# A streaming encoder layer on eight cores: weights stored by panel, keys stored two pairs at a time, large panels converted in the first dense tile

## The chip, the cores and the metric

The kernel runs on all 8 cores of one Trainium2 chip. Each core computes one prompt sequence of 4096 tokens and one sample group of 64 tokens; the cores exchange nothing. The metric is device microseconds (us) of the slowest core, as the median of several runs.

A core has TensorE (PE in the profile), VectorE (DVE), ScalarE (ACT), GpSimd (POOL) and SyncE (SP), and 16 DMA engines that all queues share. SP and ACT issue the plain transfers (queues q1 and q10 in the profile); POOL issues those that convert float32 to bf16 on the way (q0).

## What is computed

One layer, with its weights shared by a prompt group and a sample group. The reference, cut to the parts that matter:

```python
n = rms_norm(x, g_mix)
u, gate_b, gate_c, cq, ckv_raw, kr_raw, a_conv, a_mla = split_in(n @ w_in)
y_sc, new_buf = short_conv(gate_c * u, conv_buf, w_conv)
y_a = (gate_b * y_sc) @ w_conv_out
q = (rms_norm(cq, g_q) @ w_uq)                  # 16 heads of 64 + 32 (rotary)
ckv = rms_norm(ckv_raw, g_kv); kr = rope(kr_raw, pos)
k, v = mla_keys_values(concat(past_ckv, ckv), concat(past_kr, kr), w_ukv)
o = chunk-causal attention of q over k, v
y_b = o @ w_mla_out
x = x + (sigmoid(a_conv) * y_a + sigmoid(a_mla) * y_b) @ w_mix_out
x = x + memory_attend(rms_norm(x, g_mem_q), mem_k, mem_v, w_qm, w_om)
x = x + square(relu(rms_norm(x, g_mlp) @ w_up)) @ w_down
```

The sample group attends over 1024 cached tokens (`cache_ckv`, `cache_krope`) and its own 64, and over cached memory keys and values.

## The kernel before

The program has two stages. A function `plan()` writes one list of steps by hand-set costs; each engine then walks this list and emits its own part of every step, in that order, so each engine and each queue is strictly in order.

**Projection stage.** The tokens come in tiles `it` = 0 (sample) and 1 to 8 (512 prompt tokens each), in sub-tiles of 128 tokens. Each sub-tile goes through `part_a` (the 800 columns of `w_in` for q, kv and rotary key, `w_insub`), `lat` (norms, on VectorE and GpSimd) and `part_b` (transposes). Four `fill` pieces of the tile before lie between them: two `q_nope`, two `k_pair` (keys of two heads each, 128 x 512), one `q_rope` and one `v_sub`. Their results are stored to HBM scratch: `qscn`, `qscr`, `knsc`, `vsc`. VectorE copies the keys of pair `n` to the buffer `KNP[n % 2]` (line 1463) and waits until the store issued two pairs earlier has landed (`kn_st`); SP issues one store for each pair (line 1790). The q results are already stored two at a time.

Beside this, `side_work` handles the sample group: eight steps `past` (TensorE transposes 128 cached tokens into `ckvT_s` and `Ks`), then for each of the 16 heads `samp_kv`, `samp_s` (which needs `Qs`, loaded by SP in the step `load_qs`) and `samp_o`. Up to four of these come after each sub-tile of tiles 2 to 6. The memory keys of the sample group are transposed in `mem_sample`; `mem_k` and `mem_v` project the prompt's memory. Attention (`att`: scores at line 1102, exp at line 1304, product with V at line 1113) of prompt tile t = 0 already runs in this stage; its loads of one head's K and V (`Kb`, `Vb`) are issued by ACT one head ahead.

**Weights.** The large matrices are cut into 50 panels in order of use: 28 half panels (1024 x 256) and 22 full ones (1024 x 512, for `mx`, `qm`, `om`, `up`, `dn`). `convert(i)` on GpSimd issues one DMA that reads a panel's float32 columns from the weight matrix and writes bf16 to the scratch tensors `wsh` (half) and `wsf` (full), in which each of 128 partitions has its row in one piece. It first waits for conversion i - 8. The planner puts in one conversion for each `PACE1` = 9.0 us of projection work by its own costs, and each `PACE2` = 9.0 us in dense tile 0. That puts conversions 0 to 38 into the projection stage and 11 full panels into the first dense tile. On GpSimd a conversion waits for nothing else, so those that stand in a row are issued in a row.

**Dense stage.** After `stage_end`, where ACT, DVE, POOL and SP wait for all of the first stage, eight tiles of 512 tokens run the remaining layer, with attention steps in between. SP loads the panels from `wsh` and `wsf` into eight slots `wr` (line 1842), once for each tile; in tile 0 each load first waits for its conversion. GpSimd also adds the two branches (`merge`, line 1702, 16 times in tile 0 with the sample group, 8 times in the others) and squares (`up`, line 1709).

## Time and profile before

| | |
|---|---|
| median of 3 runs | 3890.85 us (3890.46 to 3900.82) |
| the profiled execution, own time | 3876.97 us |
| its span (slowest core, 7) | 3874.3 us |
| spans of the 8 cores | 3844.9 to 3874.3 us |
| TensorE busy | 3415.8 us, 88% of the span |
| mean granted TensorE clock | 0.949 on core 7 |
| bytes moved by DMA | 572.17 MB |

How to read it: in the rows below, "idle before" is how long an engine stood before an instruction, and the arrow names what ended that. Granted clock is a share of 2.4 GHz, so 1.00 is the upper level and 0.50 is the lower one (1.2 GHz). DMA share is the mean busy share of the 16 DMA engines.

### The profile page before, as it was taken

The numbers are of one execution on the slowest core, as the hardware profiler recorded it, in microseconds if no ns is written. First come the engines' busy times: TensorE is split into PE (matmuls) and PEld (weight loads), VectorE is DVE, ScalarE is ACT, GpSimd is POOL, SyncE is SP. The second block draws the span as 40 slices with busy tenths as digits, with TensorE's granted clock in tenths as the row PEclk, the third lists the DMA queues.
The fourth block names the chain that finished last, engine by engine and source line by source line (L and its number), as shares of the span: only waits on it lengthen the run. The fifth ranks groups of instructions, "written<-read, shape, count | busy, mean of one in ns | idle before, by whom it ended". The sixth has DMA issues, their size and how long they took to land.

```text
span 3874.3 us, 73337 instructions; the slowest of 8 cores (3844.9 to 3874.3 us)
## 1 busy us (share of the span) xinstructions
PE 3415.8 (88%) x24503; PEld 1744.6 (45%) x24503; DVE 1169.0 (30%) x2184; ACT 1910.2 (49%) x4027; POOL 531.6 (14%) x637
## 2 busy tenths in 40 slices
PE   4757877578899999999999999999999999899988
PEld 2334434234445454544454444445444545454433
DVE  3433543141222422242224222322232132313222
ACT  3434655334645555455545555565445555655231
POOL 2211222101022001100110011002100200020111
PEclk8877888799899999999999999999999999999999
DMA  9965899999334543554345434633453455344323
GB/s 179 153 108 117 173 210 174 176 202 183 106 100 133 178 154 107 149 194 138 106 151 181 149 112 145 197 121 131 163 159 124 135 173 161 107 146 167 125 98 120
DMA packets 287831, 572.17 MB, mean 148 GB/s; under 512 B 34144, under 2 KB 203808, under 8 KB 259816
## 3 DMA queue, kind: packets, MB, share of 16 engines
q1 hardware_dynamic: 125408, 430.83, 34.6%
q0 software_dynamic: 61712, 47.96, 10.6%
q10 hardware_dynamic: 100352, 88.69, 10.1%
q8 instruction: 212, 3.47, 0.4%
q14 instruction: 147, 1.20, 0.1%
HBM read 544.95 MB, written 108.16 MB: 169 GB/s over the span
## 4 chain that ended last, share of the span: by engine, by line
PE 71%; DMA 10%; ACT 7%; issue 5%; DVE 5%; ACTq 2%; SPq 0%; DVEq 0%; POOL 0%; POOLq 0%
PE ps L952 53%; PE ps L1102 11%; PE ps L1113 6%; DMA knsc<-knp 4%; DMA Vb<-vsc 3%; ACT junkC L1203 2%; ACT PT L1304 1%; PE ps L938 1%; DMA Kb<-knsc 1%; DVE XTm L1596 1%; ACTq L1336 1%; DMA xt<-x_p 0%; DMA gkv_b<-g_kv 0%; DVE hid L1616 0%; ACT tmpf L1382 0%
## 5 line engine op out<-in xcount | busy, mean ns | idle before, releaser
L1304 ACT ACTIVATE PT<-ps 128x512 bf16<-128x512 f32 (+3 forms) x2304 | 1181.3, 564 | 818.5 <-PE ps L1113 587.7
L1102 PE MATMUL ps<-Qb,Kb 96*128 96x512 bf16 (+4 forms) x2304 | 821.1, 376 | 122.8 <-ACT PT L1304 89.7
L952 PE MATMUL ps<-wr,hid 128*128 128x512 bf16 x3072 | 717.6, 381 | 5.5 <-DVE hid L1616 2.6
L1113 PEld LDWEIGHTS ps<-Vb,PT 128*128 128x128 bf16 x8448 | 536.4, 100 | 400.6 <-issue 73.2
L1113 PE MATMUL ps<-Vb,PT 128*128 128x65 bf16 x8448 | 640.3, 196 | 35.8 <-DMA Vb<-vsc 34.2
L952 PE MATMUL ps<-nT_p,wr 128*128 128x512 bf16 x2560 | 615.8, 385 | 24.5 <-DMA wr<-wsh 21.8
L952 PE MATMUL ps<-hT_p,wr 128*128 128x512 bf16 x2560 | 591.6, 382 | 3.3 <-DVE hT_p L1608 3.2
L1709 POOL TENSOR_TENSOR hid<-tmpf 128x512 bf16<-128x512 f32 x256 | 265.9, 1039 | 1363.3 <-ACT tmpf L1374 1339.4
L1596 DVE TENSOR_TENSOR XTm<-ps,XTm 128x512 f32<-128x512 f32 x320 | 218.9, 690 | 716.6 <-PE ps L952 716.6
L952 PEld LDWEIGHTS ps<-wr,hid 128*128 128x128 bf16 x3072 | 281.4, 98 | 304.6 <-issue 13.2
L1102 PEld LDWEIGHTS ps<-Qb,Kb 96*128 96x128 bf16 (+1 forms) x2304 | 229.4, 100 | 286.3 <-issue 157.4
L952 PEld LDWEIGHTS ps<-hT_p,wr 128*128 128x128 bf16 x2560 | 238.6, 98 | 265.3 <-issue 12.2
L952 PEld LDWEIGHTS ps<-nT_p,wr 128*128 128x128 bf16 x2560 | 233.0, 99 | 267.7 <-issue 38.9
L1374 ACT ACTIVATE tmpf<-ps 128x512 f32<-128x512 f32 (+1 forms) x288 | 159.6, 557 | 281.4 <-PE ps L952 280.9
L1702 POOL TENSOR_TENSOR hid<-tmpf 128x512 bf16<-128x512 f32 x64 | 81.0, 1265 | 1336.8 <-DVE tmpf L1580 1336.8
L1580 DVE SCALAR_TENSOR_TENSOR tmpf<-tmpf,ps 128x512 f32<-128x512 f32 (+1 forms) x144 | 91.6, 636 | 467.9 <-PE ps L952 459.7
L1203 ACT ACTIVATE junkC<-XTm 128x1024 bf16<-128x1024 f32 x96 | 101.4, 1057 | 177.4 <-DVE XTm L1596 127.4
L1350 ACT ACTIVATE tmpf<-ps 128x512 f32<-128x512 f32 (+1 forms) x144 | 80.1, 556 | 172.0 <-PE ps L952 171.9
L1540 DVE RECIPROCAL RC<-ps 128x4 f32<-128x4 f32 x128 | 22.9, 179 | 359.1 <-PE ps L1113 357.8
L952 PE MATMUL ps<-wT_p,wr 128*128 128x512 bf16 x512 | 121.0, 379 | 1.2 <-DVE wT_p L1574 1.2
L952 PE MATMUL ps<-hid,wr 128*128 128x512 bf16 x512 | 121.6, 380 | 0.0
L952 PE MATMUL ps<-w_insub,nT 128*128 128x288 bf16 (+1 forms) x512 | 114.4, 385 | 6.7 <-DVE cqn L1438 3.7
(192 smaller groups left out, 2546.1 us busy)
## 6 DMA issues: line engine op xcount, KB each, us to landing
wr<-wsf SPq DMA_DIRECT2D x176, 1024.0 KB, 5.3
wr<-wsh SPq DMA_DIRECT2D x224, 512.0 KB, 5.1
xt<-x_p SPq DMA_DIRECT2D x32, 512.0 KB, 11.3
XTm<-x_p SPq DMA_DIRECT2D x32, 512.0 KB, 9.1
y_p<-XTm SPq DMA_DIRECT2D x32, 512.0 KB, 2.7
wsh<-w_in POOLq DMA_DIRECT2D x20, 512.0 KB, 15.6
vsc<-vt SPq DMA_DIRECT2D x8, 1040.0 KB, 10.7
Vb<-vsc ACTq DMA_DIRECT2D x16, 520.0 KB, 6.3
```

The lines of the kernel that those rows point to most:

```text
L938: i = pe.transpose(out, in_, ident[0:n, 0:n])
L952: i = pe.matmul(out, lhsT=lhs(kc), rhs=rhs(kc), start=kc == 0, stop=kc == n - 1)
L1102: pe.matmul(psS[a % 3][:, c0:512], lhsT=Kb[H % 2][0:kk, it['kt'] * 128:(it['kt'] + 1) * 128], rhs=Qb[P % 2][0:kk, H % 2, c0:512], start=Tr ...
L1113: i = pe.matmul(psAcc[H % 2][:, qs * 65:qs * 65 + 65], lhsT=PT[pv % 4][:, qs * 128:(qs + 1) * 128], rhs=Vb[H % 2][:, it['kt'], :], start=i ...
L1203: step2(act.activation(out=junk[0:np_, :], in_=x_ap, func=AF.Square, bias=0.0, scale=1.0 / 32.0, accum_out=STAT[0:np_, c:c + 1]))
L1304: act.activation(out=PT[a % 4][:, c0:512], in_=psS[a % 3][:, c0:512], func=AF.Exp, bias=0.0, scale=ATTN_SCALE).then_inc(p_rdy, 1)
L1350: act.activation(out=TMP[st['m'] % NTMP][:, 0:n], in_=psC[g % NC][:, 0:n], func=AF.Tanh, bias=0.0, scale=0.5).then_inc(c_free[g % NC], 1)
L1374: act.activation(out=TMP[st['m'] % NTMP][:, 0:n], in_=psC[g % NC][:, 0:n], func=AF.Relu, bias=0.0, scale=1.0).then_inc(c_free[g % NC], 1)
L1580: dve.scalar_tensor_tensor(out=th[:, 0:n], in0=th[:, 0:n], scalar=1.0, in1=psC[g % NC][:, 0:n], op0=ALU.add, op1=ALU.mult).then_inc(c_free ...
L1596: dve.tensor_tensor(out=xs, in0=psC[g % NC][0:n, :], in1=xs, op=ALU.add).then_inc(c_free[g % NC], 1)
L1702: pool.tensor_tensor(out=ACTS[p]['mT'][:, st['i'], 0:n], in0=TMP[st['m0'] % NTMP][:, 0:n], in1=TMP[st['m1'] % NTMP][:, 0:n], op=ALU.add).t ...
L1709: pool.tensor_tensor(out=HH[p][st['G'] % 2][:, st['c'], 0:n], in0=rt[:, 0:n], in1=rt[:, 0:n], op=ALU.mult).then_inc(h_rdy, 1)
```

## The change

1. **Panels.** The host hands over each panel as it lies in `wsh` and `wsf` (`wph`, `wpf`), and all the small weights by partition as well. The source of a conversion was 1024 rows of 1 or 2 KB; it is now contiguous. The DMA becomes 16 runs of 16384 elements for a half panel and 32 for a full one.
2. **Keys.** `KNP` holds two pairs in each of two buffers; SP issues one store of 256 KB where it issued two of 128 KB, and VectorE waits for the store of two double pairs earlier.
3. **Conversions.** `PACE1` is 12.4: the projection stage holds conversions 0 to 27 (all half panels), and the first dense tile all 22 full ones.
4. **Sample group.** The cached latents, rotary keys and memory keys come transposed from the host, so `past` and `mem_sample` are gone; their loads write `ckvT_s`, `Ks` and `memKTs` at once.

```diff
--- before.py
+++ after.py
-PACE1 = 9.0
+PACE1 = 12.4
...
-        g0 = None
+        g0 = k0 = None
...
-                put('k_pair', it=it, pr=pr, g=take('g'), n=take('kn'), pb=at['pb'][it, 3])
+                gk = take('g')
+                put('k_pair', it=it, pr=pr, g=gk, g0=k0, n=take('kn'), pb=at['pb'][it, 3])
+                k0 = gk
...
-        put('samp_kv', h=h, g=take('g', 5), pb=at['pb']['past', 7])
+        put('samp_kv', h=h, g=take('g', 5), pb=at['pb'][0, 0])
...
-    def past(t):
-        at['pb']['past', t] = take('g')
-        put('past', t=t, ub=take('ub'), g=at['pb']['past', t])
-        return 0.2
-
     def side_work():
-        for t in range(8):
-            yield past(t)
         for h in range(NH):
...
-                if it == 8 and s == 1:
-                    at['su'] = take('g', 2)
-                    put('mem_sample', g=at['su'])
-                    yield 1.5
...
-    cckv = din("cckv", [PAST, 256]); ckr = din("ckr", [PAST, 32])
-    cmk = din("cmk", [NMEM, D]); cmv = din("cmv", [NMEM, D]); memp = din("memp", [NMEM, D])
+    cckvT_h = din("cckvT_h", [128, 2 * PAST]); ckrT_h = din("ckrT_h", [32, PAST])
...
+    wph = din("wph", [nh, 128, 2048]); wpf = din("wpf", [len(PANELS) - nh, 128, 4096])
+    wsub_h = din("wsub_h", [128, 8 * 800])
...
-            pan_dst[n] = wsh[ih]
+            pan_src[n], pan_dst[n] = wph[ih], wsh[ih]
...
-            pan_dst[n] = wsf[jf]
+            pan_src[n], pan_dst[n] = wpf[jf], wsf[jf]
...
-            KNP = [sa("knp%d" % i, [128, 512], BF16) for i in range(2)]
+            KNP = [sa("knp%d" % i, [128, 2, 512], BF16) for i in range(2)]
...
                 elif k == 'samp_kv':
                     h, g0 = st['h'], st['g']
+                    w.wait_ge(past_ld, 48)
...
-                    w.wait_ge(kn_st[0], 64 * (t + 1))
-                    w.wait_ge(kn_st[1], 64 * (t + 1))
+                    w.wait_ge(kn_st[0], 32 * (t + 1))
+                    w.wait_ge(kn_st[1], 32 * (t + 1))
...
-                    w.wait_ge(kn_st[n % 2], 16 * (n // 2))
-                    dve.tensor_copy(out=KNP[n % 2][:, :], in_=psC[g % NC][:, :]).then_inc(c_free[g % NC], 1)
+                    w.wait_ge(kn_st[n // 2 % 2], 16 * (n // 4))
+                    dve.tensor_copy(out=KNP[n // 2 % 2][:, n % 2, :], in_=psC[g % NC][:, :]).then_inc(c_free[g % NC], 1)
...
-                pool.dma_start(out=pan_dst[n].rearrange("p (kc c) -> p kc c", kc=8),
-                               in_=pan_src(n).rearrange("(kc p) c -> p kc c", p=128)).then_inc(cv_st[i % 8], 16)
+                pool.dma_start(out=pan_dst[n], in_=pan_src[n]).then_inc(cv_st[i % 8], 16)
...
-            w.wait_ge(init_dve, 1)
-            pool.dma_start(out=cckv_bf[:], in_=cckv.rearrange("(t p) c -> p t c", p=128)).then_inc(past_ld, 16)
-            pool.dma_start(out=ckr_pad[:, :, 64:96], in_=ckr.rearrange("(t p) c -> p t c", p=128)).then_inc(past_ld, 16)
+            pool.dma_start(out=ckvT_s[:, :, 0:PAST], in_=cckvT_h.rearrange("p (c t) -> p c t", c=2)).then_inc(past_ld, 16)
+            for i in range(2):
+                pool.dma_start(out=KsB[i][64:96, 0:PAST], in_=ckrT_h).then_inc(past_ld, 16)
...
-                    it, pr, n = st['it'], st['pr'], st['n']
-                    w.wait_ge(*cfree(st['g']))
-                    sp.dma_start(out=knsc[pr][:, (it - 1) * 512:it * 512], in_=KNP[n % 2][:, :]).then_inc(kn_st[n % 2], 16)
+                    it, pr, b = st['it'], st['pr'], st['n'] // 2 % 2
+                    if pr % 2:
+                        w.wait_ge(*cfree(st['g0']))
+                        w.wait_ge(*cfree(st['g']))
+                        sp.dma_start(out=knsc[pr - 1:pr + 1, :, (it - 1) * 512:it * 512].rearrange("c p t -> p c t"),
+                                     in_=KNP[b][:, :, :]).then_inc(kn_st[b], 16)
...
+    def rows(a):
+
+        n, c = a.shape
+        return np.ascontiguousarray(a.reshape(n // 128, 128, c).transpose(1, 0, 2).reshape(128, n // 128 * c))
...
+    def pan(m, i):
+        if m in half_src:
+            src, c0 = half_src[m]
+            return rows(src[:, c0 + 256 * i:c0 + 256 * i + 256])
+        if m == 'dn':
+            return rows(w_down0[1024 * (i // 2):1024 * (i // 2) + 1024, 512 * (i % 2):512 * (i % 2) + 512])
+        return rows(full_src[m][:, 512 * i:512 * i + 512])
+
```

TensorE, projection stage, tile 2, first sub-tile, where the transposes of the cached tokens stood. Before (`cckv_bf`, `ckr_pad` are the cached latents and rotary keys):

```order
L938 MATMUL ps<-ident,xn 128x128 x8
L938 MATMUL ps<-ident,cckv_bf 128x128 x2
L938 MATMUL ps<-ident,ckr_pad 96x128
L938 MATMUL ps<-ident,cckv_bf 128x128 x2
L938 MATMUL ps<-ident,ckr_pad 96x128
L938 MATMUL ps<-ident,cckv_bf 128x128 x2
L938 MATMUL ps<-ident,ckr_pad 96x128
L938 MATMUL ps<-ident,cckv_bf 128x128 x2
L938 MATMUL ps<-ident,ckr_pad 96x128
L952 MATMUL ps<-w_insub,nT 128x512 x8
```

The same place of the changed program (`Qs` are the queries of the sample group):

```order
L909 MATMUL ps<-ident,xn 128x128 x8
L923 MATMUL ps<-ckvT_s,w_uk_sb 64x512 x4
L923 MATMUL ps<-ckvT_s,w_uk_sb 64x64 x2
L990 MATMUL ps<-w_uv_sb,ckvT_s 128x64 x16
L990 MATMUL ps<-w_uv_sb,ckvT_s 64x64 x2
L1002 MATMUL ps<-Qs,Ks 128x64 x8
L1006 MATMUL ps<-Qs,Ks 64x64
L923 MATMUL ps<-ckvT_s,w_uk_sb 64x512 x4
L923 MATMUL ps<-ckvT_s,w_uk_sb 64x64 x2
L990 MATMUL ps<-w_uv_sb,ckvT_s 128x64 x16
```

The first heads of the sample group moved two sub-tiles forward, and with them the first use of `Qs`.

GpSimd, end of the projection stage and start of dense tile 0. Before (`hid` and `mT_s` are written by the merges, `t_` and `qr` belong to `q_rope`):

```order
L1675 TENSOR_TENSOR t_<-t_,rfs 128x512
L1679 TENSOR_TENSOR qr<-t_ 128x512
L1635 DMA wsf<-w_down 1024x1x512 x2
L1635 DMA wsf<-w_up 1024x1x512 x2
L1635 DMA wsf<-w_down 1024x1x512 x2
L1635 DMA wsf<-w_up 1024x1x512 x2
L1702 TENSOR_TENSOR hid<-tmpf 128x512
L1702 TENSOR_TENSOR mT_s<-tmpf 128x64
L1635 DMA wsf<-w_down 1024x1x512
L1702 TENSOR_TENSOR hid<-tmpf 128x512
```

After:

```order
L1610 TENSOR_TENSOR t_<-t_,rfs 128x512
L1614 TENSOR_TENSOR qr<-t_ 128x512
L1571 DMA wsf<-wpf 32x16384 x7
L1635 TENSOR_TENSOR hid<-tmpf 128x512
L1635 TENSOR_TENSOR mT_s<-tmpf 128x64
L1571 DMA wsf<-wpf 32x16384
L1635 TENSOR_TENSOR hid<-tmpf 128x512
L1635 TENSOR_TENSOR mT_s<-tmpf 128x64
L1635 TENSOR_TENSOR hid<-tmpf 128x512
L1571 DMA wsf<-wpf 32x16384
```

And behind the last merge of that tile, where no conversion stood before:

```order
L1635 TENSOR_TENSOR hid<-tmpf 128x512
L1635 TENSOR_TENSOR mT_s<-tmpf 128x64
L1571 DMA wsf<-wpf 32x16384 x7
L1642 TENSOR_TENSOR hid<-tmpf 128x512
L1571 DMA wsf<-wpf 32x16384
```

Seven full panels now stand in a row at the start of the tile, six singly between its merges, seven in a row behind the last merge and two between the squares.

## Rows read from the trace of the kernel before

**Rows 1.** The page: busy tenths of TensorE in 40 equal slices of the span.
```profile
PE   4757877578899999999999999999999999899988
```

**Rows 2.** Stretches: us, busy of each engine (instructions), clock, DMA share, GB/s.
```profile
420.00:530.00 110.00, 91.82 (x723) 50.78 (x722) 60.48 (x128) 70.81 (x182) 34.57 (x57) 0.95 0.91 189
530.00:757.00 227.00, 155.26 (x1049) 79.59 (x1046) 74.61 (x154) 101.82 (x229) 46.75 (x61) 0.84 1.04 183
757.00:776.00 19.00, 0.64 (x2) 0.29 (x3) 0.36 (x3) 0.00 (x0) 6.00 (x7) 0.56 0.99 187
776.00:900.00 124.00, 93.13 (x794) 48.86 (x793) 46.47 (x131) 42.45 (x91) 2.42 (x3) 0.90 1.01 194
900.00:1190.00 290.00, 264.85 (x2279) 142.23 (x2278) 66.93 (x127) 156.12 (x360) 45.10 (x65) 0.95 0.48 126
1190.00:1600.00 410.00, 390.43 (x2852) 198.79 (x2851) 117.09 (x200) 217.61 (x443) 45.52 (x48) 0.99 0.46 145
```

**Rows 3.** Waits, 0 to 775: engine, line, releaser: us in total, times, longest.
```profile
DVE knp L1463 <- DMA knsc<-knp: 89.4, 18, 11.0
...
PE ps L952 <- DVE knp L1463: 59.9, 16, 8.8
```

**Rows 4.** Timeline, 530 to 555: start, us, engine, line, operation, idle before.
```profile
531.20 0.42 SPq L1790 DMA_DIRECT2D knsc<-knp  x1
...
553.43 0.69 DVE L1463 CAST knp<-ps 128x512 bf16<-128x512 f32 x1 [8.95 <-DMA knsc<-knp]
...
554.27 1.86 PE L952 MATMUL ps<-cqnT,w_uqr_sb 128*128 128x512 bf16 x4 [7.89 <-DVE knp L1463]
```

**Rows 5.** Waits of TensorE, 180 to 360.
```profile
PE ps L1102 <- DMA Kb<-knsc: 25.8, 8, 9.2
...
PE ps L1113 <- DMA Vb<-vsc: 9.1, 4, 3.4
```

**Rows 6.** DMA queues, 0:30, 180:360, 757:900: packets, MB, share of 16 engines.
```profile
q0 software_dynamic: 1546, 2.38, 58.1%
...
q0 software_dynamic: 9341, 4.71, 24.9%
...
q0 software_dynamic: 8186, 8.26, 50.0%
```

**Rows 7.** Timeline, 96 to 101: the second group of four past steps.
```profile
96.13 0.28 PE L938 MATMUL ps<-ident,cckv_bf 128*128 128x128 bf16 x2
...
98.41 1.23 DVE L1424 TENSOR_TENSOR nT<-ps,gcols 128x1024 bf16<-128x1024 bf16 x1
...
100.77 4.41 PE L952 MATMUL ps<-w_insub,nT 128*128 128x512 bf16 x16 [0.23 <-DVE Ks L1486]
```

**Rows 8.** Timeline of SP, 79 to 91, and from the view of Qs its landing.
```profile
79.36 0.81 SPq L1786 DMA_DIRECT2D qsr_s<-qr  x1
89.98 0.65 SPq L1802 DMA_DIRECT2D Qs<-qsn_s  x1
...
DMA to landing us min/median/max: 3.2/3.5/3.8
```

**Rows 9.** Chain that ended last, 757:900: start us, us, what.
```profile
759.33 15.69 DMA wr<-wsh
...
782.55 27.22 DMA Vb<-vsc
```

**Rows 10.** Waits of TensorE, 757 to 900.
```profile
PE ps L952 <- DMA wr<-wsh: 21.8, 2, 20.1
PE ps L1113 <- DMA Vb<-vsc: 18.9, 3, 9.1
...
PE ps L1102 <- DMA Kb<-knsc: 2.0, 1, 2.0
```

**Rows 11.** Timeline, 663 and 706: the second load for mem_v, and mem_v.
```profile
663.64 1.16 POOL L1694 DMA_DIRECT2D wm<-w_vm  x1 [2.72 <-PE ps L952]
...
706.08 8.06 PE L952 MATMUL ps<-wm,nT 128*128 128x512 bf16 x32
```

More of the change, by code:

```diff
@@ L674, in build_program @@
     x_p = din("x_p", [T, D]); x_s = din("x_s", [TS, D])
[L675 to L679 removed]
+    cckvT_h = din("cckvT_h", [128, 2 * PAST]); ckrT_h = din("ckrT_h", [32, PAST])
+    cmkT_h = din("cmkT_h", [128, 8 * NMEM]); cmv = din("cmv", [NMEM, D]); memp = din("memp", [NMEM, D])
+    nh = sum(1 for n in PANELS if n[0] in HALF)
+    wph = din("wph", [nh, 128, 2048]); wpf = din("wpf", [len(PANELS) - nh, 128, 4096])
+    wsub_h = din("wsub_h", [128, 8 * 800])
+    g_q = din("g_q", [512]); w_uqn = din("w_uqn", [128, 4 * 1024])
+    w_uqr = din("w_uqr", [128, 4 * 512])
     g_kv = din("g_kv", [256])
[L681 to L684 removed]
+    w_uk = din("w_uk", [128, 2 * 1024]); w_uv = din("w_uv", [128, 2 * 1024])
+    w_km = din("w_km", [2, 128, 8 * 512]); w_vm = din("w_vm", [2, 128, 8 * 512]); g_final = din("g_final", [D])
     identf = din("identf", [128, 128])
@@ L736, in build_program @@
     pb_sub = {st['i']: st for st in steps if st['k'] == 'part_b'}
-    pb_past = [st for st in steps if st['k'] == 'past'][-1]['g']
     ot_g = {st['P']: st['g'] for st in steps if st['k'] == 'ot'}
@@ L1005, in _ @@
                               lambda kc: w_uv_sb[:, kc, hf * 512:(hf + 1) * 512], 2)
-                elif k == 'past':
-                    t, g = st['t'], st['g']
-                    w.wait_ge(past_ld, 32)
-                    pb = bank(g)[:, :].bitcast(BF16)
-                    for c in range(2):
-                        tr(pb[:, c * 128:(c + 1) * 128], cckv_bf[:, t, c * 128:(c + 1) * 128], 128)
-                    tr(pb[0:96, 256:384], ckr_pad[:, t, :], 128, c_full[g % NC])
                 elif k == 'samp_kv':
                     h, g0 = st['h'], st['g']
+                    w.wait_ge(past_ld, 48)
                     w.wait_ge(*cfree(st['pb']))
@@ L1062, in _ @@
                            c_full[g % NC] if c == 7 else None)
-                elif k == 'mem_sample':
-                    w.wait_ge(cmk_ld, 16)
-                    for s in range(2):
-                        g = st['g'] + s
-                        pb = bank(g)[:, :].bitcast(BF16)
-                        for c in range(8):
-                            tr(pb[:, c * 128:(c + 1) * 128], mb[:, s, c * 128:(c + 1) * 128], 128,
-                               c_full[g % NC] if c == 7 else None)
                 elif k in ('mem_k', 'mem_v'):
@@ L1257, in _ @@
                              in_=psC[f % NC][:, :].rearrange("p (h d) -> p h d", d=64)).then_inc(c_free[f % NC], 1)
-                elif k == 'past':
-                    t, g = st['t'], st['g']
-                    w.wait_ge(*cfull(g))
-                    act.copy(out=KsB[1][64:96, t * 128:(t + 1) * 128],
-                             in_=psC[g % NC][:, :].bitcast(BF16)[64:96, 256:384]).then_inc(cq_rdy, 1)
                 elif k == 'samp_kv':
@@ L1511, in _ @@
                         "p (c t) -> p c t", c=8)).then_inc(c_free[g % NC], 1)
-                elif k == 'mem_sample':
-                    for s in range(2):
-                        g = st['g'] + s
-                        w.wait_ge(*cfull(g))
-                        dve.tensor_copy(out=memKTs[:, :, s * 128:(s + 1) * 128],
-                                        in_=psC[g % NC][:, :].bitcast(BF16).rearrange("p (c t) -> p c t", c=8)
-                                        ).then_inc(c_free[g % NC], 1)
                 elif k == 'mem_k':
@@ L1694, in _ @@
                         pool.dma_start(out=WM[hf][:],
[L1695 to L1696 removed]
+                                       in_=w_vm[hf].rearrange("p (kc c) -> p kc c", kc=8)).then_inc(wm_ld[hf], 16)
                 elif k == 'dense':
```

74 lines of the change are left out of this document (22 added, 52 removed).

## The prediction

> **What bounds the kernel now.** I read the page's slices first [rows 1]. From the twelfth slice on TensorE is busy eight to nine tenths or more; the argument is about what lies ahead of that and just behind it, the first 1190 us. Next the stretches [rows 2]. From 1190 to 1600 TensorE works 390.4 of 410 us at a clock of 0.99, and nothing in the change touches that. Before that it does not: from 530 to 757 it works 155.3 of 227 us at 0.84, with a DMA share of 1.04, while from 420 to 530, the same kind of work with attention and sample heads beside it, it works 91.8 of 110 us at 0.95. At the stage border (757 to 776) it stands still for 19 us. From 776 to 900 it works 93.1 of 124 us with the DMA engines full (1.01), and from 900 to 1190, with a share of 0.48, 264.9 of 290.
>
> Then the waits. VectorE waits 89.4 us for landed key stores, and TensorE 59.9 us for those copies [rows 3]. One case shows the mechanism: a store issued at 531.20 holds its buffer until the next tenant's copy at 553.43, and TensorE, whose PSUM banks are all taken, starts its next product after 7.89 us [rows 4]. A buffer is wanted again one sub-tile later (some 13 us at full pace), and the store takes longer than that. In the middle of the stage TensorE waits 25.8 + 9.1 us for K and V of single heads [rows 5]. At the border the first weight panel ends a wait of 20.1 us, and V loads cost 18.9 us more up to 900 [rows 10].
>
> **What a conversion costs the DMA engines** [rows 6]. With rows of 504 bytes written (4.71 MB in 9341 packets) q0 takes 24.9% of 180 us x 16 engines: 77 ns a packet. With 1009 bytes (757 to 900) it is 50.0% of 143 us: 140 ns. With 1539 bytes (0 to 30, mostly the small weights): 180 ns. A line through the shortest and the longest gives 27 ns for a packet and 0.10 ns for a byte; the middle point lies 13 ns above it. So a half panel costs 5.0 us of all 16 engines now and 3.3 as long runs, a full one 9.1 and 6.6. In the projection stage 28 x 5.0 + 11 x 9.1 = 240 us of DMA work become 28 x 3.3 = 92. That is an extrapolation: no packet of the trace is as long as the new runs (64 KB read). Bounds are no gain per panel, and 27% of a full one.
>
> The Trainium skill, "DMA: Bandwidth & Descriptors", section "Why small descriptors are slow", gives a fixed overhead of about 3 cycles a packet against 32 bytes per cycle. By my estimate from these figures a read of 1 KB loses 9% and one of 2 KB 4%, where the line above says a third and a quarter. The rows disagree with so small a price; by it a panel would cost nearly what it costs now, and the sum below would lose the term of the border (6) and some 5 more in tile 0.
>
> **The change part by part**, against the profiled execution's own 3876.97 us, which is 13.9 us under the median of 3890.85.
>
> *Keys in two double pairs.* The buffer is wanted again two sub-tiles later, some 26 us at full pace, where the longest release in [rows 4] took 22. The store waits of 530 to 757 go even at today's latency, and that latency falls too. Worth: at an unthrottled 0.95 the 155.3 us of TensorE work are 155.3 x 0.84 / 0.95 = 137 us; at the busy share of 420 to 530 (91.8/110 = 0.83) this takes 165 us, a saving of **62**. Bounds: 30 (only half of the wait goes, because the next late thing takes its place) and 74 (busy share 0.90, the waits of [rows 3] taken out and nothing else). The q stores have had the same two double buffers all along and are in none of my rows. On SP the first pair's store now waits for the second pair's copy; behind it stand the `qscr` store, outputs and the next x load, a us or two later, which nobody waits for.
>
> *K and V loads of t = 0.* They queue with conversions. The queue's share in that stretch falls from 24.9% to about 3.3/5.0 x 9.0/12.4, that is 12%. I take half of the 34.9 us [rows 5]: **17**; bounds 0 (pure latency) and 35.
>
> *Past steps.* Eight of them in two groups; the second holds TensorE from 96.13 to 100.77, of which the next group would have waited until nT is done at 99.64 anyway [rows 7]. Between 2 x 1.1 and 2 x 4.6; since later heads move up and the last two slots empty, I take **6**. Transposing the memory keys (`mem_sample`) goes: 16 transposes, **2** (0 to 3).
>
> *A new wait.* The first sample head now stands where the past steps stood, and needs `Qs`. SP issues that load at 89.98, once the last q store, issued at 79.36, has landed, and it takes 3.5 us [rows 8]: `Qs` is there at about 94. TensorE is just behind that store's sub-tile and, by my estimate, through the first head's keys and values near 84. In order behind it on TensorE wait the next sub-tile's `part_a` and everything after. Cost **+8**; bounds +3 (store and load land in half the time) and +15.
>
> *Stage border.* Of the 15.69 us in which the first panel lands [rows 9] part is old conversions' backlog, which is gone; but seven new ones are issued at the same moment. I take 20.1 x 6.6/9.1 = 14, a saving of **6**; bounds -14 and +6.
>
> *Start of the program.* The small weights and caches in long rows: **3** (0 to 8), since the first product waits mostly for x and gains.
>
> *First dense tile.* 22 full panels instead of 11 and a backlog. q0's work from the border on was 0.500 x 143 = 72 us up to 900 [rows 6]; now it is 22 x 6.6 = 145 us, in two bursts of 7 x 6.6 = 46 us with singles between and behind. Where q0 works, the rest needs the other half, so two congested stretches of some 92 us stand against one of 143. The 20.9 us of K and V waits [rows 10] grow with this by 184/143: **+6**. Bounds -15 and +35. A panel of the second burst, issued at the end of the merges, is used over 100 us later, so lateness is no term. The GpSimd ring of eight covers a burst of seven.
>
> *Attention steps* that leave the stage (257 instead of 269 there) are done later at equal cost: 0. TensorE's work from 1190 us on: 0.
>
> Sum: -62 - 17 - 6 - 2 + 8 - 6 - 3 + 6 = **-82**. The profiled execution would take 3795, and the median 3890.9 - 82 = **3809 us**.
>
> **The rivals.**
> - *The next wait takes the place* (3857). For `mem_v` the second load of `w_vm` is issued at 663.64 and used at 706.08 [rows 11], and 14 us of store waits lie between; K and V of the heads, in a sub-tile of 13 us instead of 20, are wanted sooner. If half of the key term and all of the K and V term are given back, -82 + 31 + 17 = -34. For it: the DMA share is full in [rows 2] for more reasons than conversions. Against: 420 to 530 ran at full pace with a share of 0.91.
> - *Slower: long runs hold the DMA engines* (3921). While a run of 64 KB is read, about 3.3 us by the line above, that engine serves nobody else. If the other queues then get one row a turn, the first products, which need 8 rows of the tile's `nT` and 8 of the panel on each engine, wait for all 14 turns of the burst: 46 + 15.7 us at the border instead of 20.1, that is +42 where I have -6. The second burst catches K and V loads in the same way, up to +40, and the eight singles 3 us each, +24: -82 + 48 + 40 + 24 = +30. It decides from the point where a turn holds an engine for about 3 us and lets another queue have only one row. For it: no run of this length is in the trace. Against: a V load already took 27.22 us [rows 9] at 140 ns a packet, so long turns are there now. The Trainium skill ("DMA: Bandwidth & Descriptors", "Queues, rings and completion order") says that an engine drains a whole packet, of up to 64 descriptors, from one ring before it switches; by that rule a turn of 64 rows of today's conversion is as long as two of the new runs, and this rival falls.
> - *More than I count* (3753). If all K and V waits up to 900 go with the backlog, -17 in the stage and -27 in tile 0 (0 instead of 20.9 + 6), and the key term reaches its bound, -12: -138.
> - *No change* (3891). The copies' wait turns one to one into a wait for PSUM banks or x tiles. Against it speaks the stretch from 420 to 530.
>
> **How the numbers follow.** The forecast (a saving of 55 to 110) has 0.58; next wait in its place 0.18; slower 0.10; more 0.10; no change 0.04. Faster by over 0.3% (11.7 us, about what a measurement can tell from no change): 0.58 + 0.17 + 0.10 = 0.85; within: 0.05; slower: 0.10. For 8 in 10 the range takes the forecast, most of the first rival and the nearer part of "more": 3760 to 3875.
>
> **What would show it.** Right: no VectorE wait for `knsc` stores above 10 us in all, the stage border near 675 instead of 757 with a clock of 0.9 or more in its last 200 us, a half panel landing in under 8 us, one wait of 5 to 12 us for `Qs` near 84 us. Wrong: a first panel that lands later than 16 us after its issue, V waits above 40 us in tile 0, q0 time per MB not below 8 us, or a last stretch of the stage that stays at 17 us or more for a sub-tile.

## The result and the profile after

The changed kernel is slower: 3945.99 us median against 3891.81 in the same session; without the disturbed runs (in some executions one die runs at a lower clock; the comparisons leave those out) the ratio is 1.0123, with a 95% interval of 1.0095 to 1.015. That is +48 us where the forecast said -82, outside the range of 3760 to 3875. The rival called *Slower: long runs hold the DMA engines* (3921, chance 0.10) came true, with +48 us where its sum gave +30. The profiled execution has a span of 3928.6 us and a clock of 0.941.

The page's slices (TensorE, its clock, DMA engines); the first line answers to [rows 1]:

```profile
PE   3757877288389998999899999999999999899978
...
PEclk8877988599699999999999999999999999999999
DMA  7555887968834543454345534543453355344323
```

Two holes are new: the eighth slice (2) is the stage border, the eleventh (3) is the end of the merges. Stretches, with the columns of [rows 2]:

```profile
420.00:530.00 110.00, 87.52 (x684) 47.99 (x694) 63.33 (x132) 72.59 (x189) 33.35 (x57) 0.98 0.88 198
530.00:713.00 183.00, 138.80 (x938) 72.45 (x954) 70.47 (x143) 93.58 (x205) 38.89 (x56) 0.84 0.78 175
713.00:779.00 66.00, 1.34 (x19) 0.75 (x16) 0.36 (x3) 2.13 (x5) 3.24 (x7) 0.53 1.03 132
779.00:900.00 121.00, 106.94 (x978) 59.03 (x994) 50.62 (x141) 52.37 (x115) 5.72 (x8) 0.95 0.68 188
900.00:1190.00 290.00, 192.32 (x1632) 104.15 (x1656) 53.08 (x100) 119.34 (x278) 32.59 (x51) 0.84 0.69 129
1190.00:1600.00 410.00, 386.28 (x2880) 200.18 (x2930) 116.11 (x199) 220.37 (x459) 50.38 (x60) 1.00 0.44 142
```

The border comes at 713 instead of 757, 44 us earlier (the forecast said 82). Both are read on the slowest core; the mean over all eight cores is 705 against 747, 42 us. Then TensorE does 1.3 us of work in 66 us, where it stood 19 before. From 779 to 900 it gains (106.9 of 121 us against 93.1 of 124), and from 900 to 1190 it loses 72.5 us of work against [rows 2]. From 1190 on nothing differs that matters.

Waits up to 779 (engine, line, releaser: us, times, longest), which answer to [rows 3] and [rows 5]:

```profile
DVE knp L1414 <- PE ps L923: 70.8, 56, 9.3
...
PE ps L1059 <- ACT PT L1256: 44.6, 26, 9.9
...
PE ps L1059 <- DMA Kb<-knsc: 36.7, 9, 10.8
...
DVE xn L1363 <- DMA gkv_b<-g_kv: 31.1, 1, 31.1
...
PE ps L1070 <- DMA Vb<-vsc: 9.2, 3, 6.8
...
PE ps L1002 <- DMA Qs<-qsr_s: 5.8, 1, 5.8
```

No key copy waits for a store any more (89.4 us before); what it waits for now is TensorE (70.8 us, 32.0 before). On TensorE, K loads (36.7 us, 27.0 before) and exp (`PT`, 44.6 us, 20.9 before) took the place of part of the 59.9 us for those copies. The wait for `Qs` is the predicted one. The gains `gkv_b`, a 128 KB load, end a wait of 31.1 us (19.7 before). Waits of TensorE from 779 to 1190, and the one that the second hole is (timeline):

```profile
PE ps L923 <- DMA wr<-wsh: 78.3, 3, 66.1
PE ps L1070 <- DMA Vb<-vsc: 65.8, 3, 61.8
```
```profile
1060.73 0.38 PE L1070 MATMUL ps<-Vb,PT 128*128 128x65 bf16 x4 [61.78 <-DMA Vb<-vsc]
```

So 66.1 + 61.8 = 128 us lie in two waits, each behind one burst of seven conversions. It is the same on the other cores: the first wait is 63 to 76 us on each of the eight, and K and V loads end 51 to 80 us of waits in the 490 us behind the border. The DMA queues say how. Packets, MB, share of the 16 engines, of 0:30, 180:360 and 713:779 (compare [rows 6]):

```profile
q0 software_dynamic: 699, 3.21, 63.8%
...
q0 software_dynamic: 224, 3.67, 15.6%
...
q0 software_dynamic: 302, 6.78, 89.5%
q1 hardware_dynamic: 575, 1.59, 10.6%
```

In the burst a packet of q0 writes 6.78 MB / 302 = 22 KB and holds its engine for 0.895 x 66 x 16 / 302 = 3.1 us. SP's queue gets 1.9 packets for each of them, and with that 10.6% of the engines. Before, with packets of 1 KB and the engines full as well (0.99), q0 had 51.5% at the same place and q1 39.9%. `nT_p` lands 36 us after its issue, and the first product waits for its panel until 779, when 6.78 of the 7.3 MB of the seven converted panels are written; all seven take 7 x 9.1 = 64 us of the engines.

### The profile page after: what moved, and what is told of

Its sections match the earlier page's. It is cut to its first block, busy times and chain, and to the rows that moved or that the text cites. A ratio compares the mean times of both kernels' runs of the same rounds, so it can differ in the third digit from the quotient of the medians.

```text
span 3928.6 us, 72718 instructions; the slowest of 8 cores (3901.7 to 3928.6 us)
## 1 busy us (share of the span) xinstructions
PE 3355.9 (85%) x24037; PEld 1734.0 (44%) x24463; DVE 1165.3 (30%) x2165; ACT 1905.4 (49%) x4019; POOL 511.2 (13%) x638
## 4 chain that ended last, share of the span: by engine, by line
PE 70%; ACT 7%; DMA 6%; issue 6%; DVE 5%; another core or an unknown queue 3%; ACTq 2%; DVEq 0%; SPq 0%; POOL 0%; POOLq 0%
PE ps L923 52%; PE ps L1059 10%; PE ps L1070 6%; DMA Vb<-vsc 3%; ACT junkC L1160 2%; DMA Kb<-knsc 2%; ACT PT L1256 2%; PE ps L909 1%; ACTq L1288 1%; DVE XTm L1532 1%; DMA gkv_b<-g_kv 1%; ACTq L1265 1%; DMA xt<-x_p 0%; ACT tmpf L1334 0%
## 5 line engine op out<-in xcount | busy, mean ns | idle before, releaser
L923 PE MATMUL ps<-wr,hid 128*128 128x512 bf16 x2958 | 700.7, 380 | 14.2 <-DVE hid L1552 2.8
L923 PE MATMUL ps<-nT_p,wr 128*128 128x512 bf16 x2450 | 603.1, 385 | 79.1 <-DMA wr<-wsh 71.5
L923 PE MATMUL ps<-hT_p,wr 128*128 128x512 bf16 x2462 | 575.3, 380 | 11.8 <-DVE hT_p L1544 3.9
L923 PE MATMUL ps<-w_insub,nT 128*128 128x288 bf16 (+1 forms) x489 | 104.8, 373 | 16.0 <-DVE cqn L1389 6.9
```

The lines of the kernel that those rows point to most:

```text
L923: i = pe.matmul(out, lhsT=lhs(kc), rhs=rhs(kc), start=kc == 0, stop=kc == n - 1)
```

## The experiments

The four experiments e1 to e4 share one chip, e5 to e8, e9 to e12 and e13 with e14 another each; every ratio is to the kernel before on the same chip. Behind a ratio stands its 95% interval. The profile lines are those of the slowest core. Within one execution the cores reach the stage border up to 36 us apart (726 to 760 before, 672 to 705 in e4, 715 to 751 in e9), so where two borders are compared, the mean over the eight cores is given too; all of them stand in a table at the end of this section.

**e1: shorter runs.** The changed kernel with

```diff
-                pool.dma_start(out=pan_dst[n], in_=pan_src[n]).then_inc(cv_st[i % 8], 16)
+                pool.dma_start(out=pan_dst[n].rearrange("p (h x) -> h p x", x=1024),
+                               in_=pan_src[n].rearrange("p (h x) -> h p x", x=1024)).then_inc(cv_st[i % 8], 16)
```

> The changed kernel, its conversions written as rows of 1024 elements (4 KB read, 2 KB written) instead of runs of 16384; same bytes, same order, same moments. Turn theory (one run of 64 KB is one turn of a DMA engine of about 3 us, in which other queues get one row): a turn is now a sixteenth as long, so the wait for the first panel at the stage border falls from 66 us to 15 to 25, the V wait behind the second burst from 62 to under 25, and the time to about 3860 (ratio to before 0.985 to 0.997). Amount theory (seven full panels are simply 60 us of work of all 16 engines, whatever their rows): border wait stays above 45 us and the time within 10 us of the changed kernel, 3930 to 3950 (ratio 1.01 to 1.015).

Measured: ratio 1.007 (1.0042 to 1.0097), 3897 to 3925 us. TensorE's waits up to 1190, and q0 in 180:360, then q0 and q1 at the border (749:766):

```profile
PE ps L1059 <- DMA Kb<-knsc: 85.5, 18, 13.4
PE ps L1070 <- DMA Vb<-vsc: 67.2, 13, 22.5
...
PE ps L1002 <- DMA Qs<-qsr_s: 20.1, 1, 20.1
PE ps L923 <- DMA wr<-wsh: 17.3, 3, 15.8
```
```profile
q0 software_dynamic: 13830, 3.59, 16.0%
...
q1 hardware_dynamic: 1105, 3.55, 69.5%
q0 software_dynamic: 742, 0.41, 18.5%
```

The two holes are gone as the turn theory said (15.8 and at most 22.5 us), but the time did not follow. The edit did not do what it was meant to: 3.59 MB in 13830 packets are 260 bytes each, not 2 KB. A half panel now took 34 us to land instead of 7, so conversions were always in flight, and K loads of 64 KB took 8.0 us where they took 2.9. Too small packets have their price too, in the latency of the other loads: the border comes 34 us later than in the changed kernel by the mean of the cores, and K and V loads end 73 us of TensorE's waits ahead of it, against 46. So e1 says that the holes go with the long runs, and nothing about what shorter runs save in time.

**e2 and e3: `PACE1` back at 9.0**, with the long runs (e2) and with e1's rows (e3).

> The changed kernel with its long runs, but PACE1 back at 9.0: 39 conversions in the first stage, 11 full panels in dense tile 0. Turn theory: fewer long runs at the border but still some in a row, so a border wait of 30 to 45 us instead of 66, no second burst in the way of K and V (gain 40 to 50 there), but eleven full panels of long runs more among the loads of the first stage, 10 to 30 us lost; about 3900 (3880 to 3925). Amount theory: all of what item 3 costs comes back and items 1, 2 and 4 keep their gain: 3830 to 3860.

> Both: rows of 1024 elements and PACE1 = 9.0. Turn theory: short turns everywhere, the first stage costs a little more for eleven more conversions than in e1, dense tile 0 a little less: 3840 to 3870, within 15 us of e1, and at least 30 us under e2. Amount theory: equal to e2 within 10 us, since only the amounts in each stage count.

Measured: e2 1.0092 (1.0075 to 1.0109), e3 1.0076 (1.0058 to 1.0093). Eleven full panels less in dense tile 0 gave back only 12 us (on another chip than the changed kernel's 1.0123). In e2 seven conversions stand in a row at the border all the same (issued together at 764), and the wait for the first panel is 72.8 us, with q0 at 89.6% of the engines in 764:836. So `PACE1` is not what makes the border wait. Neither theory comes out of the two cleanly: e2's time (3918 to 3920 us) lies in the turn theory's range, but its border wait of 72.8 us is far above the 30 to 45 expected; e3 is within 10 us of e2, as the amount theory said, but with e1's packets of 260 bytes it could not show what short turns do.

**e4: the kernel before with `PACE1` = 12.4 alone.**

> The kernel before with PACE1 = 12.4 alone: its rows of 512 to 2048 bytes, single key stores, past steps, but all 22 full panels in dense tile 0 and seven in a row at its start and behind the merges. Turn theory: bursts of short rows share the engines, so border wait at most 30 us (20.1 before) and a time within 15 us of before (ratio 0.996 to 1.004). Amount theory: the stage gets shorter by up to 30 us, dense tile 0 longer by 80 or more: ratio 1.01 to 1.02.

Measured: **0.9846 (0.9829 to 0.9863)**, 3821 to 3827 us. Neither theory had this time: the third item, of which I had expected little by itself, is worth -60 us alone (-53 to -67). The stretch before the border, the border, and the DMA view of 530:676 (for a group of issues: KB each, median us to landing):

```profile
530.00:676.00 146.00, 120.76 (x886) 64.07 (x899) 63.82 (x130) 86.76 (x192) 38.97 (x50) 0.92 0.97 191
676.00:692.00 16.00, 4.25 (x41) 2.51 (x41) 1.05 (x5) 4.90 (x10) 6.01 (x7) 0.70 0.93 226
```
```profile
q0 software_dynamic: 10924, 7.05, 41.5%
...
knsc<-knp SPq DMA_DIRECT2D x20, 128.0 KB, 9.5
```

The same view of the kernel before:

```profile
q0 software_dynamic: 10027, 10.54, 57.4%
...
knsc<-knp SPq DMA_DIRECT2D x16, 128.0 KB, 17.1
```

Key stores land in 9.5 us instead of 17.1, still one pair at a time, and the border comes at 676 instead of 757, by the mean of the cores at 688 instead of 747. These 59 us, about what I had booked on the key pairs (62), come from taking conversions out of the stage: from 530 to 757 q0 wrote 16.00 MB before, and from 530 to 676 it writes 7.05 MB here. VectorE's waits for key stores up to 775 fall from 89.4 us to the first of these lines; the second is e7's, of which more below:

```profile
DVE knp L1463 <- DMA knsc<-knp: 29.2, 10, 5.3
DVE knp L1449 <- DMA knsc<-knp: 56.9, 9, 12.6
```

The burst of seven at the border is there too, with short packets, and costs 11.5 us.

**e5 to e7: which item loses 110 us.** e5 lets the conversions of the changed kernel read the old matrices again; e6 does so for the small weights as well, so that items 2, 3 and 4 are left; e7 puts the panels of item 1, and nothing else, on top of e4. In e5 and e6:

```diff
-                pool.dma_start(out=pan_dst[n], in_=pan_src[n]).then_inc(cv_st[i % 8], 16)
+                pool.dma_start(out=pan_dst[n].rearrange("p (kc c) -> p kc c", kc=8),
+                               in_=pan_src(n).rearrange("(kc p) c -> p kc c", p=128)).then_inc(cv_st[i % 8], 16)
...
```

> The changed kernel, its conversions reading the old weight matrices again (1024 pieces of 256 or 512 elements), the small weights still by partition. e4 showed that PACE1 alone wins 1.5%, so 110 us of loss lie in items 1, 2 and 4 together. If the form of the panels' conversions causes it (turn theory, now in another dress: e1's rows came out as packets of 268 bytes and did not test it): border wait under 20 us, V waits in dense tile 0 under 25, and 3800 to 3845, at or under e4 but for the 10 us that the program's start lost. If the key pairs or the sample group cause it: 3880 to 3930, no matter how the panels are read.

> The changed kernel without item 1: panels and small weights from the old matrices; key pairs, PACE1 = 12.4 and the sample group as changed. Panels theory: 3790 to 3830, 5 to 15 us under e5 because the wait for the first x tile goes back from 34 to 23 us. Keys or sample group theory: 3880 or more.

> The kernel before with PACE1 = 12.4 (e4, 3827) and, of item 1, the panels alone, as runs of 16384 elements; small weights, key stores and sample group as before. Panels theory: the whole loss comes with this one edit: border wait above 45 us, V wait behind the second burst above 40, 3900 to 3945. Keys or sample group theory: 3800 to 3840.

Measured: e5 0.9899 (0.9821 to 0.9977), e6 **0.9817** (0.9749 to 0.9884; 3811 to 3821 us), e7 **1.0129** (1.0047 to 1.0212). One edit turns e4's 0.9846 into 1.0129, the ratio of the whole change (1.0123). e7's waits of TensorE from 640 to 1190, and its queues at the border (709:775):

```profile
PE ps L938 <- DMA wr<-wsh: 71.0, 2, 64.9
PE ps L1099 <- DMA Vb<-vsc: 70.0, 2, 68.4
...
PE ps L938 <- DVE knp L1449: 16.0, 2, 11.6
```
```profile
q0 software_dynamic: 284, 6.46, 85.1%
q1 hardware_dynamic: 652, 1.90, 12.7%
```

Both holes, with the old key stores and the old sample group. e6 has neither, with the new ones (640 to 1190, and its border, 682:697):

```profile
PE ps L1088 <- DMA Vb<-vsc: 27.0, 8, 7.8
PE ps L941 <- DMA wr<-wsh: 15.1, 2, 14.8
```
```profile
q0 software_dynamic: 874, 0.89, 53.7%
q1 hardware_dynamic: 560, 1.58, 36.9%
```

Between e5 and e6 lie the small weights: about 30 us (3836, 3842 and 3866 against 3811, 3813 and 3821), not clear of the intervals of the two ratios. Half of that is seen on every core: in e5 the first x product waits 33 to 38 us, in e6 19 to 25, for the same little load of gains, and the border comes 15 us later by the mean.

**e8: runs of 2048 and 4096 elements.** 16 unused elements behind each row of the scratch panels keep the rows apart:

```diff
-    wsh = dint("wsh", [nh, 128, 2048])
-    wsf = dint("wsf", [len(PANELS) - nh, 128, 4096])
+    wsh = dint("wsh", [nh, 128, 2064])[:, :, 0:2048]
+    wsf = dint("wsf", [len(PANELS) - nh, 128, 4112])[:, :, 0:4096]
```

> The changed kernel with 16 unused elements behind each partition's row of the scratch panels, so that a conversion is 128 rows of 2048 elements (half panel) or 4096 (full) instead of runs of 16384. Turn length theory: turns a quarter to an eighth as long, border wait 15 to 35 us in place of 66, 3850 to 3890, between the long runs and the old pieces. If another property of the contiguous source matters than the length of its runs: border wait within 10 us of 66 and 3930 to 3950, or, if rows come out as small packets as in e1, landing times of 30 us or more and 3900 to 3925.

Measured: 3947.61 us, with cores 0 to 3 at a clock of 0.93 and cores 4 to 7 at 0.95, so no ratio is given; the spans of cores 4 to 7 are 3876 to 3899 us against 3875 to 3924 in e7. The expected 3850 to 3890 us did not come; the border wait did (15 to 35 us). TensorE from 640 to 1190, and the queues of 698:748:

```profile
PE ps L1070 <- DMA Vb<-vsc: 59.5, 4, 38.5
PE ps L923 <- DMA wr<-wsh: 54.8, 6, 27.5
```
```profile
q0 software_dynamic: 560, 4.18, 66.0%
q1 hardware_dynamic: 819, 2.52, 25.1%
```

A packet writes 7.5 KB and holds its engine for 0.94 us. With e1, e6 and the changed kernel this makes a row by length of the packet, at the same place of the program:

| q0 packet | q0 / q1 share | longest wait for `wr` |
|---|---|---|
| 0.55 KB (e1) | 18.5% / 69.5% | 15.8 us |
| 1.0 KB (e6) | 53.7% / 36.9% | 14.8 us |
| 7.5 KB (e8) | 66.0% / 25.1% | 27.5 us |
| 22 KB (after) | 89.5% / 10.6% | 66.1 us |

By the mean of the eight cores the longest waits are 15.7, 14.4, 32.4 and 69.5 us.

**e13: contiguous source, short pieces.** e5 and e6 changed the place of the source together with the length of the pieces. Here every panel is a contiguous matrix of 1024 rows, read with e6's DMA.

> e6 (item 1 undone, 3811 to 3821 there) with every panel handed over as a contiguous matrix of 1024 rows, read in the old pieces of 256 or 512 elements: the source lies together as in item 1, the pieces written are as short as before. If the length of the turns costs: within 10 us of e6, 3805 to 3830, border wait under 20 us. If it is the contiguous place of the source: 3880 or more, border wait above 40 us.

Measured: 0.9817 (0.9797 to 0.9837), the same as e6; 3818 to 3827 us; longest wait for `wr` 11.5 us, for V 8.7 us. Whether the source lies together makes no difference that these runs can tell; the length of the pieces does.

**e9: items 2 and 4 alone**, `PACE1` = 9.0 and old sources.

> The kernel before with items 2 and 4 alone: keys in double pairs, sample group as changed, PACE1 = 9.0, old sources of all weights. The prediction gave these edits 62 of its 82 us (key pairs) and 8 more. If the double buffer frees what the stores held: border from 757 to about 700 and 3815 to 3840. If the time of the last stretch is set by the DMA engines' work and not by the buffer (e4 lost two thirds of the key waits and 81 us of the stage by moving 11 conversions out, with single stores): the waits only move to other lines, border above 735, 3865 to 3895.

Measured: 0.9892 (0.9807 to 0.9976), 3843 to 3859 us. The stretch before the border, and waits up to 760:

```profile
530.00:751.00 221.00, 155.68 (x1017) 77.61 (x1015) 75.20 (x153) 101.09 (x225) 46.75 (x61) 0.82 1.05 183
```
```profile
PE ps L1088 <- DMA Vb<-vsc: 36.8, 14, 7.2
PE ps L1077 <- DMA Kb<-knsc: 35.4, 12, 10.8
PE ps L941 <- DMA wm<-w_vm: 14.1, 2, 10.7
PE ps L1020 <- DMA Qs<-qsr_s: 13.0, 1, 13.0
DVE knp L1432 <- DMA knsc<-knp: 8.9, 2, 5.8
```

The store waits go (8.9 us left of 89.4), and little else does: the border is at 751, the busy share before it 155.7/221 = 0.70 against 155.3/227 = 0.68 in [rows 2], and K, V and `w_vm` loads wait instead, in the same full DMA engines (1.05). The slowest core understates it: by the mean of the cores the border comes 19 us earlier (728 against 747), TensorE's waits for the key copies fall by 53 us and its waits for K and V ahead of the border grow by 23. The time lies between the two expectations: 16 us under before in the profiled executions, 42 by the ratio, whose interval spans 9 to 75. On top of `PACE1` = 12.4 the two items gave nothing that these runs can tell (e6 0.9817, e4 0.9846, on different chips).

**e12: long runs for the half panels alone**, otherwise e6.

> e6 (item 1 undone) with the half panels alone as long runs; these are all the conversions of the first stage and none of dense tile 0. My cost line (fewer packets, less engine time) says that the stage gets shorter: border at 670 to 680 instead of 682, 3800 to 3815. Turn theory: single long runs hold back key stores and K and V loads as in e7 (border at 709 against 676 in e4): border at 695 to 715, 3830 to 3850.

Measured: 0.9873 (0.9804 to 0.9941), 3835 to 3858 us, and the border at 701 instead of 682. Fewer packets do not shorten the stage; they lengthen it by 22 us by the mean of the cores (693 against 672), and by 11 in e7 against e4 (698 against 688). In e7 the time can be followed to the key stores. The median landing in 530:709 is shorter than e4's (5.8 against 9.5 us), but the longest is 25.5 against 13.5 us, VectorE waits longer for them (the second line under e4), and TensorE's waits for the key copies grow by 9 us by the mean of the cores.

```profile
DMA to landing us min/median/max: 1.8/5.8/25.5
```

In e12, with double pairs, the store waits are small (5.7 us), and no single line of waits holds the 22 us.

**e10, e11 and e14: the bursts taken apart.** In dense tile 0 a conversion waits until TensorE has finished the group ahead of it in the list: with long runs (e10), with e6's pieces (e11), with e13's (e14).

```diff
-            put('conv', i=i)
+            put('conv', i=i, g=cnt['g'] - 1 if 'last_g' in at else None)
...
+                    if st['g'] is not None:
+                        w.wait_ge(*cfull(st['g']))
                     convert(st['i'])
```

> The changed kernel with its long runs, but each conversion of dense tile 0 waits until TensorE has finished the group that stands ahead of it in the list of steps, so that the two bursts of seven become single panels some 9 us of TensorE work apart. Turn theory: what costs is a run of long turns in one piece; border wait 15 to 30 us in place of 66, V waits under 25 in place of 66, gain 60 to 90 us: 3850 to 3885; what the long runs cost inside the first stage (border at 713 instead of 682) and at the start stays. If long turns hurt as much one at a time: the same sum in smaller waits of K and V, 3910 to 3945.

> e6 (item 1 undone) with the same pacing of the conversions in dense tile 0. Its burst has short turns, a border wait of 15 us and 27 us of V and K waits behind it. If these come from the burst: both fall to about half, 3790 to 3805. If from the total of conversion work in that tile: within 5 us of e6, 3808 to 3822.

> e13 with each conversion of dense tile 0 waiting for the TensorE group ahead of it in the list. e11 said that pacing takes 17 us off (3794 against 3811). If short turns and pacing are all that matters, 3785 to 3805 and 10 to 25 us under e13 on the same chip; if e11 was the chip's own difference, within 5 us of e13.

Measured: e10 0.9956 (0.9911 to 1.0001), e11 **0.9759** (0.968 to 0.9839; 3794 and 3804 us), e14 0.9778 (0.9745 to 0.981) where e13 on the same chip has 0.9817. e10's waits of TensorE from 640 to 1190:

```profile
PE ps L1070 <- DMA Vb<-vsc: 36.6, 4, 14.7
...
PE ps L1059 <- DMA Kb<-knsc: 9.5, 4, 4.3
PE ps L923 <- DMA wr<-wsh: 8.2, 1, 8.2
```

The same 22 long panels, one at a time: 66.1 becomes 8.2 us, 61.8 becomes 14.7, and the ratio falls by 0.017, some 65 us. What is left against e11 (0.020) goes with the long runs of the first stage and of the start, where the border comes 41 us later by the mean of the cores (703 against 661); behind the border the waits are as short as e11's. With short pieces, pacing takes another 18 us (e14 against e13, means 3804 and 3822, and no run of one within the other's). Of that 6 us are shorter waits for panels (the table below), and 5 us a border that comes earlier although the edit does not touch the first stage. In e11 the waits for K and V behind the border were expected to fall to half as well; they stayed (32 us against e6's 33), so most of this gain is not explained. e11 and e14 beat both kernels.

**All eight cores.** Three readings of every trace, as means over the cores: the time at which SP issues the first load of `nT_p` (the stage border, with the earliest and the latest core), TensorE's waits for `wr`, and its waits for K and V, both in the 490 us behind that. "Sum" adds the three differences to the kernel before.

| | border | `wr` | K, V | sum | by the ratio (95%) |
|---|---|---|---|---|---|
| before | 747 (726 to 760) | 17 | 23 | | |
| after | 705 (685 to 715) | 75 | 71 | +63 | +48 (37 to 58) |
| e1 | 739 (730 to 749) | 17 | 62 | +31 | +27 (16 to 38) |
| e2 | 749 (729 to 765) | 72 | 8 | +42 | +36 (29 to 42) |
| e3 | 778 (765 to 787) | 24 | 31 | +45 | +30 (23 to 36) |
| e4 | 688 (672 to 705) | 10 | 23 | -66 | -60 (-67 to -53) |
| e5 | 687 (678 to 694) | 13 | 36 | -51 | -39 (-70 to -9) |
| e6 | 672 (659 to 682) | 15 | 33 | -68 | -71 (-98 to -45) |
| e7 | 698 (676 to 710) | 67 | 66 | +44 | +50 (18 to 82) |
| e8 | 703 (687 to 722) | 57 | 63 | +36 | |
| e9 | 728 (715 to 751) | 19 | 19 | -21 | -42 (-75 to -9) |
| e10 | 703 (691 to 714) | 8 | 32 | -45 | -17 (-35 to 0) |
| e11 | 661 (650 to 668) | 7 | 32 | -87 | -94 (-124 to -63) |
| e12 | 693 (684 to 702) | 12 | 31 | -51 | -49 (-76 to -23) |
| e13 | 680 (669 to 693) | 15 | 31 | -62 | -71 (-79 to -63) |
| e14 | 675 (663 to 683) | 9 | 30 | -73 | -86 (-99 to -74) |

The three terms account for the time of the change and of most runs within 15 us; e9 and e10 are 21 and 28 us off, and e10's trace is of its fastest run (3846 us of 3846 to 3886). So the 110 us that the panels cost between e4 and e7 are 11 us in the first stage, 57 us of waits for panels and 43 us of waits for K and V behind the border.

## Why the prediction was wrong

The step that failed first is the choice between the sum and its rival *Slower*. The sum gave the border -6 and dense tile 0 +6, as if 22 panels of 6.6 us were only so much work to be shared; the rival said that the length of a turn decides, from about 3 us on. My own line gave the new turn as 3.3 us, and it measured 3.1. The point from which the rival decides was reached by my own number. That the two agree so closely is luck: the line's 3.3 us were for a run that writes 32 KB, and the packets of the trace write 22 KB, for which it gives 2.3 us. I set it aside with two reasons. One was a V load of 27.22 us in [rows 9], which was a load behind many short turns and says nothing of long ones. The other was the rule of the Trainium skill ("DMA: Bandwidth & Descriptors", "Queues, rings and completion order") that an engine drains a whole packet of up to 64 descriptors before it switches, by which today's turns would be as long already. I took the ceiling for the rule: the same section gives about 9 to 17 descriptors as typical, which by my estimate, at 140 ns a row, is a turn of 1.3 to 2.4 us and shorter than a new run. The shares at the border speak against my use of it: 51.5% to 39.9% with 1 KB packets, 89.5% to 10.6% with 22 KB ones.

Point by point, against the working on record:

- *Stage border*, -6 with bounds -14 and +6: measured +46 (66.1 against 20.1), +53 by the mean of the cores. The rival's 46 + 15.7 = 62 us for this wait came within 4, with some luck: it had 14 turns of 3.3 us on each engine where the trace has 302 / 16 = 19 of 3.1, 59 us, and the 15.7 us added made up for that. What my term took for granted was that the burst gets only its share of the engines and the panel's load the rest.
- *First dense tile*, +6 with bounds to +35: the second burst alone cost 61.8 us (the rival said 40); by the mean of the cores the waits for K and V grew by 47. In e10 neither long wait is there, which shows the row of conversions as their cause, and e13 has the same rows of conversions without the waits, which shows the length of the pieces. It takes both.
- *The cost line*, 3.3 and 6.6 us of all engines for a panel: a half panel measured 0.156 x 180 / 7 = 4.0, against 5.0 before. A full one measured 0.895 x 66 / 6.78 = 8.7 us per MB, 9.1 us, which is what it cost before. The line was drawn through 504 to 1539 bytes and put to use at 32 KB. The stated bound "no gain per panel" was the true end for the full ones.
- *Keys in two double pairs*, -62 with bounds -74 and -30: in e9, with the sample group's change beside it, the border moved 19 us by the mean of the cores (6 on the slowest). The reading that the store waits set the pace was half right: they were long because stores took 17.1 us to land, and they took that because q0 had 57% of the engines. e4 removed the cause and moved the border by 59 us; e9 removed the symptom, and other loads wait in its place, for 23 us of the 53. This is the rival *The next wait takes its place* for this term; my reason against it, that 420 to 530 ran at full pace at a share of 0.91, overlooked that the stretch from 530 on had a share of 1.04.
- *Item 3*, to which I gave no term of its own in the stage beyond half of the K and V waits: -60 us by itself (e4). The working had the 11 x 9.1 = 100 us of DMA work that leave the stage, and put a number on them only for K and V.
- *K and V loads*, -17: 34.9 us before, 19.1 + 6.8 = 25.9 after in 180:360, so -9; but over the whole stage they end 46 us of TensorE's waits against 39 before, by the mean of the cores, so nothing was gained.
- *`Qs`*, +8 with bounds 3 and 15: 5.8 us. Right. It cost 20.1 us in e1 and 13.0 in e9, where the DMA engines were slower to answer.
- *Start*, -3 (0 to -8): +10. The wait for the first product grew from 23.5 us to 34.0 (22.8 to 36.9 by the mean of the cores), behind the load of `gkv_b`. In every trace whose small weights come by partition (after, e1, e2, e3, e5, e8, e10) it is 33 to 41 us, and in every other 19 to 26. In 0:30 q0 takes 63.8% of the engines where it took 58.1%, and q1 28.4% where it took 37.3%, which fits the reading of the border; it was not tested by itself.
- *Past steps and `mem_sample`*, -8: nothing in the runs separates them from the key pairs.
- The sum of the parts by the runs: -60 for item 3 (e4), +110 for the panels (e7 less e4: 0.0283, give or take 33 us), -2 for all the rest (1.0123 less 1.0129, give or take 34). That is +48, as it must be, since the three are differences from one run to the next. The -2 holds the small weights (some +30, e5 less e6) and items 2 and 4 together, which with item 3 already in place gave -11 us that the intervals do not tell from nothing (e6 less e4).

Of the signs that the prediction named, these came: no store waits over 10 us, and a single `Qs` wait. A half panel landed in 7.2 us in 180:360, but in 8.4 by the median of all 28, where under 8 was named. The border was neither near 675 nor at a clock of 0.9. Of the four signs for wrong three came: a first panel later than 16 us, V waits above 40 us, and q0 above 8 us per MB for the full panels (8.7; 7.7 for the half ones). The fourth, a last stretch at 17 us or more for a sub-tile, is a draw: the last eight took 132.6 us, 16.6 each.

Open: why the panels' long runs cost 11 to 22 us inside the first stage, where they stand alone, was read from waits and landings in e7, is unexplained in e12, and was not tested by itself. The 30 us of the small weights rest on three runs of each, whose intervals overlap; the wait at the start explains some 14 of them. Most of what pacing gave with short pieces is unexplained. e8's time was not settled.

## What to carry to other kernels

A transfer with longer runs is cheaper for itself by little or nothing beyond 1 KB a packet here (8.7 us per MB at 1 KB, 7.7 at 16 KB, 8.7 at 22 KB), and dearer for everyone who shares the engines: work out how long one packet holds an engine and how many such packets stand in a row ahead of a load that somebody waits for. Here background transfers did best in short pieces (0.5 to 1 KB; 260 bytes was too short), spread over time by a wait on the compute engine, and out of the stretches whose DMA share is already 1. When several engines wait for transfers in such a stretch, removing one wait by another buffer moves a good part of it to the next load (e9); removing bytes shortened all of them (e4). And a stage's length read from the slowest core alone can mislead by tens of us: compare all cores.

## What was not expected of the hardware

- With packets of 22 KB in one queue another queue got 1.9 packets for each of them and 10.6% of the engines; with packets of 1 KB it had 37 to 40% (e6 and before). For each packet of q0 it got 1.9 packets in the one case (2.3 in e7) and 0.6 to 1.5 in the others (e6, e8, e1), while the ratio of their shares runs from 0.12 to 3.8; so over these windows the split goes more by packets than by bytes or time.
- From 504 bytes a packet (77 ns) to 22 KB (3.1 us) the engine time per MB fell only from 9.5 us (24.9% of 180 us for 4.71 MB) to 8.7 us. The lowest was 7.7 us, with the half panels' packets of 16 KB (15.6% of 180 us for 3.67 MB).
- Packets of 260 bytes took less engine time per MB (0.160 x 180 / 3.59 = 8.0 us) than those of 504 bytes (9.5), and yet K loads took 8.0 us instead of 2.9 to land (e1).
- A form of the DMA that names rows of 1024 elements came out as packets of 260 bytes (half panels) and 550 bytes (full ones) in the trace, and one of 16384 elements as packets of 16 to 22 KB. The length of a packet is to be read from the trace.
